# First transfers cut small, three first weight chunks split in halves, and the memory squares moved off GpSimd

## Chip, cores and metric

The kernel runs on all 8 cores of one Trainium2 chip, one program per core. The time is in device microseconds of the slowest core. No core talks to another; core c holds one of eight sample sequences and repeats most of the prompt's work.

## What is computed

Two layers of a decoder step. Cut to what the change touches:

```python
h  = rmsnorm(x, norm1[0])                 # x: 512 prompt + 8 sample tokens, 1024 wide
z  = h @ conv_w_in[0]                     # 12 chunks of 128 columns for the GLU, 2 for the memory queries
u  = z[..., :768] * sigmoid(z[..., 768:1536])   # then a causal depthwise conv of width 31
kv = rmsnorm(mem, mem_norm[0]) @ w_mem_kv[0]    # 256 memory tokens -> keys and values
qm = rmsnorm(z[..., 1536:] by head, mem_q_norm[0])
# memory attention, LayerNorm, output projection, SwiGLU; then a forgetting-attention layer
```

## The kernel before, in words

Every engine runs a program written out by hand, in order; semaphores join them. Each 128-column weight chunk (128 x 1024 float32) lands in one of four `raw` slots, ScalarE rounds it to fp32r (`hi_to`, L1022, into `wH`), VectorE subtracts to get the rest (`lo_to`, L456, into `wL`), and TensorE forms three products high x high, high x low, low x high with the activations, which are split the same way (`aH`, `aL`). There are three slots of `wH` and `wL`, so chunk n waits until chunk n - 3 is used (`w_used`).

Chunks go in the order 0 and 1 (memory queries, `C_QM`), 2 and 3 (first convolution pair, `C_CONV[0]`), 4 to 7 (memory keys and values, `C_MEM[0]`), 8 and 9 (second pair), and so on. The norm of x is not applied ahead of the products: the sum of squares of x is gathered beside them (squares L1073, sums L502 in `rb`), brought to all partitions by a product with ones (`sum_squares`, L1465), and its inverse root `r0` (Sqrt L1078, reciprocal L505) multiplies the results afterwards (`tmp` at L508, `glu` at L534).

The opening, in the order of each engine:

- SyncE issues chunk 0, a quarter of x, all of `params`, chunk 1, the other quarters of x, chunks 2 and 3, memory (`memT`, two halves), the convolution history, and then each chunk as a raw slot is free.
- ScalarE: split 0, then for each of 8 slices of x the scaled rounding `aH` (L1070) and the square (L1073), with chunk 1 after the first; chunk 2; Sqrt L1078 with its table load; chunks 3 and 4; memory slices `mH` (L1034).
- VectorE: the low halves of the same (`aL` L494, `lo_to` L456), the sums, chunks 2 and 3; then it waits for the root, takes the reciprocal, scales the queries, and goes on with chunks 4 and 5, the memory slices (`memory_lo`, L469) and `glu(0)`.
- TensorE: chunks 0 and 1 slice by slice (L1500), the sum, chunk 2, chunk 3, `head_sums`, memory chunks 4 to 7 (L1454) with `memory_sums` ahead of the last, chunk 8.
- GpSimd: once x and memory are in, it squares the memory and adds it up (`msq`, L2065 and L2068), then issues four loads of sample keys and values (L2071, L2072), then builds the diagonal weights of convolution pair 0 (`diagonals(0)`, L2056). `diagonals(1)` waits until TensorE is done with `taps(0)`.

`glu(c)` on VectorE (L534, a Tanh of ScalarE at L1085, L536, L540) ends with `u_done`; TensorE waits for `u_done` of pair c before it begins pair c + 1 of the accumulators. After `glu(0)` VectorE splits 6 and 7, does `finish_head(0)` (reciprocal L513), `memory_norm` (L623), splits 8 and 9, taps, split 10 and `memory_kv`. Ahead of split 8 ScalarE takes the Sqrt of `memory_sums` (L1144).

Of the kernel before, what the change touches and what calls it, by code (L numbers as in the profile page):

```python
# [18 lines left out]
ALU = mybir.AluOpType  # L19
# [70 lines left out]
Q_AHEAD = {C_Q + 1: 6, C_Q + 3: 7, C_Q + 5: 8}  # L90
NC_LO = 32
# [71 lines left out]
def build(nc):  # L163
# [20 lines left out]
    with ExitStack() as ctx:  # L184
# [195 lines left out]
        x_in = [sem(f"x_in{i}") for i in range(4)]  # L380
# [60 lines left out]
        def _(dve):  # L441
# [47 lines left out]
            link(nc.vector.memset(rb[:], 0.0))  # L489
            lo_to(C_QM)  # L490
            dve.wait_ge(ev("params_in"), 16)
            for j in range(KD):
                dve.wait_ge(vH_done, j + 1)
                nc.vector.scalar_tensor_tensor(out=aL[:, j], in0=xT[:, j], scalar=vec[:, V_N1 + j:V_N1 + j + 1], in1=aH[:, j].bitcast(F32),  # L494
                                               op0=ALU.mult, op1=ALU.subtract).then_inc(a_ready, 1)
                if j == 0:
                    lo_to(C_QM + 1)
                else:
                    dve.wait_ge(sq_done, j)
                    if j > 1:  # L500
                        dve.wait_ge(sq_added, j - 1)
                    nc.vector.tensor_tensor(rb[:], rb[:], sq[:, (j - 1) % 2], ALU.add).then_inc(sq_added, 1)  # L502
            lo_to(C_CONV[0] + 1)
# [13 lines left out]
            def spread_queries():  # L517
# [7 lines left out]
                dve.wait_ge(ev("pages_in"), 16)  # L525
                nc.vector.tensor_scalar(idx[:], idx[:], float(PG), vec[:, V_PART:V_PART + 1], ALU.mult, ALU.add).then_inc(ev("idx_done"), 1)
# [54 lines left out]
            for s in range(SLOTS):  # L581
# [422 lines left out]
        def _(act):  # L1004
# [61 lines left out]
            hi_to(C_QM)  # L1066
            act.wait_ge(ev("params_in"), 16)
            for j in range(KD):
                act.wait_ge(x_in[j // 2], 16)
                nc.scalar.activation(aH[:, j], xT[:, j], ACT.Copy, scale=vec[:, V_N1 + j:V_N1 + j + 1]).then_inc(vH_done, 1)  # L1070
                if j >= 2:
                    act.wait_ge(sq_added, j - 1)
                nc.scalar.activation(sq[:, j % 2], xT[:, j], ACT.Square).then_inc(sq_done, 1)  # L1073
# [53 lines left out]
            for s in range(SLOTS):  # L1127
# [3 lines left out]
                if s == 0:  # L1131
                    memory_hi(0, 0)
                    for z in range(MP):
                        head_square(z)
                    memory_hi(0, 1)
# [280 lines left out]
        def _(pe):  # L1416
# [41 lines left out]
            def sum_squares(r, bank):  # L1458
# [3 lines left out]
                sources = (rb[:],) if r else (rb[:], sq[:, (KD - 1) % 2])  # L1462
                for n, src in enumerate(sources):
                    for h in range(2):
                        mm = nc.tensor.matmul(ps[:, bank + h, 0:HT], ones, src[:, h * HT:(h + 1) * HT], start=(n == 0), stop=(n == len(sources) - 1))  # L1465
# [26 lines left out]
            for k in range(KD):  # L1492
                pe.wait_ge(a_ready, k + 1)
                for z in range(MP):
                    if k == 0:
                        pe.wait_ge(lo_done, C_QM + z + 1)
                    s = (C_QM + z) % SLOTS_W
                    for n, (weights, a) in enumerate(((wH, aH), (wH, aL), (wL, aH))):
                        for h in range(2):
                            mm = nc.tensor.matmul(ps[:, 2 * QM_SLOT[z] + h, 0:HT], weights[s][:, k * P:(k + 1) * P], a[:, k, h * HT:(h + 1) * HT],  # L1500
                                                  start=(k == 0 and n == 0), stop=(k == KD - 1 and n == 2))
                    if k == KD - 1:
                        mm.then_inc(w_used, 1)
            sum_squares(0, 2)


# [70 lines left out]
            for s in range(SLOTS):  # L1577
# [9 lines left out]
                if part == 0:  # L1587
                    if c:
                        pe.wait_ge(u_done, c)
                    product(C_CONV[c], 0, aH, aL, 0, KD, True, True)  # L1590
# [385 lines left out]
        def _(sp):  # L1976
# [34 lines left out]
            def x_part(i):  # L2011
                sp.dma_start(xT[:, 2 * i:2 * i + 2], dram["x_T"][:, 2 * i:2 * i + 2]).then_inc(x_in[i], 16)

            load_to(C_QM)
# [3 lines left out]
            x_part(1)  # L2018
            x_part(2)
            x_part(3)  # L2020
# [25 lines left out]
        def _(pool):  # L2046
# [13 lines left out]
            for i in range(4):  # L2060
# [5 lines left out]
            for n, half in enumerate((4, 2, 1)):  # L2066
                pool.wait_ge(step("memory_norm", "squares")[0], n + 1)
                nc.gpsimd.tensor_tensor(msq[:, 0:half], msq[:, 0:half], msq[:, half:2 * half],  # L2068
                                        ALU.add).then_inc(step("memory_norm", "squares")[0], 1)
# [3 lines left out]
            pool.wait_ge(ev("consts0_in"), 16)  # L2073
            diagonals(0)
# [204 lines left out]
```

## Time and profile before

| | |
|---|---|
| median of 3 runs | 913.61 us (912.32 to 913.88) |
| profiled execution | 912.13 us |
| its span, slowest core (core 3) | 910.2 us |
| spans of the other cores | 899.4 to 907.9 us |
| TensorE busy | 866.3 us (95%) |
| VectorE, ScalarE, GpSimd busy | 552.1, 366.4, 92.1 us |
| bytes moved | 130.74 MB |

The span runs from the first to the last instruction of core 3; the execution's own time is 1.9 us more. A busy TensorE isn't one at its peak.

### The profile page before, as it was taken

What the parts mean: (1) busy time and instruction counts of PE and PEld (TensorE: products, weight loads), DVE (VectorE), ACT (ScalarE), POOL (GpSimd) and SP (SyncE); (2) the same over time, 40 slices, a digit from 0 to 9 for tenths busy, and PEclk for the clock granted to TensorE, in tenths of its full rate; (3) what the DMA queues carried; (4) which work ended last, traced back from release to release, by engine and by line L of the source; (5) the groups of instructions that cost most, each with busy time, mean ns of one, the idle gap of its engine ahead of it and who ended that gap; (6) DMA issues with size and microseconds to landing.
All of it is one profiled execution on the core that took longest, in us unless ns stands there. A gap on an engine that the chain in (4) does not pass through costs nothing.

```text
span 910.2 us, 15669 instructions; the slowest of 8 cores (899.4 to 910.2 us)
## 1 busy us (share of the span) xinstructions
PE 866.3 (95%) x6717; PEld 745.1 (82%) x6717; DVE 552.1 (61%) x717; ACT 366.4 (40%) x542; POOL 92.1 (10%) x97
## 2 busy tenths in 40 slices
PE   3998999989999999999999999999999988889998
PEld 3986767569999999999999999999988754445554
DVE  5898767677654444444444434435438875489987
ACT  5643332266532222222222223223445222488775
POOL 0600002200000000000000000001342060000000
PEclk9999999999999999999999999999999997999999
DMA  9643433533433333333232232323859377399993
GB/s 252 181 137 108 134 100 85 102 88 94 116 93 95 93 94 93 89 88 89 91 91 85 81 110 82 89 90 86 286 163 295 107 221 243 118 292 302 334 325 122
DMA packets 38733, 130.74 MB, mean 144 GB/s; under 512 B 6736, under 2 KB 6928, under 8 KB 38408
## 3 DMA queue, kind: packets, MB, share of 16 engines
q1 hardware_dynamic: 34264, 111.61, 40.9%
q0 software_dynamic: 4256, 16.87, 6.7%
q10 hardware_dynamic: 144, 1.25, 0.4%
q8 instruction: 53, 0.87, 0.4%
q14 instruction: 16, 0.13, 0.1%
HBM read 118.45 MB, written 4.75 MB: 135 GB/s over the span
## 4 chain that ended last, share of the span: by engine, by line
PE 76%; DVE 12%; ACT 6%; issue 3%; DMA 1%; another core or an unknown queue 1%; SPq 0%; DVEq 0%; ACTq 0%
PE ps L1430 49%; PE ps L1442 6%; PE ps L1702 5%; PE ps L1644 4%; PE ps L1518 3%; ACT wH L1022 3%; DVE wL L456 3%; DVE rb L743 2%; PE ps L1500 1%; DMA raw<-w_conv 1%; PE ps L1454 1%; PE ps L1858 1%; DVE rb L513 1%; PE ps L1554 1%
## 5 line engine op out<-in xcount | busy, mean ns | idle before, releaser
L456 DVE TENSOR_TENSOR wL<-raw,wH 128x1024 fp32r<-128x1024 f32 (+1 forms) x144 | 175.1, 1219 | 145.8 <-ACT wH L1022 139.7
L1022 ACT ACTIVATE wH<-raw 128x1024 fp32r<-128x1024 f32 (+1 forms) x144 | 148.0, 1032 | 168.6 <-PE ps L1430 141.3
L1430 PE MATMUL ps<-aH,wH 128*128 128x260 f32 x992 | 202.6, 285 | 3.7 <-DVE u_all L540 2.6
L1430 PE MATMUL ps<-aH,wL 128*128 128x260 f32 x992 | 200.5, 284 | 0.0
L1430 PE MATMUL ps<-aL,wH 128*128 128x260 f32 x992 | 200.0, 283 | 0.0
L1430 PEld LDWEIGHTS ps<-aH,wH 128*128 128x128 f32 x992 | 153.7, 189 | 8.4 <-DVE u_all L540 3.4
L1430 PEld LDWEIGHTS ps<-aH,wL 128*128 128x128 f32 x992 | 153.5, 189 | 0.0
L1430 PEld LDWEIGHTS ps<-aL,wH 128*128 128x128 f32 x992 | 153.1, 189 | 0.0
L1430 PE MATMUL ps<-gH,wH 128*128 128x260 f32 x352 | 71.0, 283 | 0.0
L1430 PE MATMUL ps<-gH,wL 128*128 128x260 f32 x352 | 70.7, 282 | 0.0
L1430 PE MATMUL ps<-gL,wH 128*128 128x260 f32 x352 | 70.7, 282 | 0.0
L456 DVE TENSOR_TENSOR wL<-raw_late,wH 128x1024 fp32r<-128x1024 f32 x50 | 61.1, 1223 | 13.4 <-ACT wH L1022 12.9
L1022 ACT ACTIVATE wH<-raw_late 128x1024 fp32r<-128x1024 f32 x50 | 52.9, 1060 | 17.7 <-PE ps L1442 13.2
L1430 PEld LDWEIGHTS ps<-gL,wH 128*128 128x128 f32 x352 | 54.4, 188 | 0.0
L1430 PEld LDWEIGHTS ps<-gH,wL 128*128 128x128 f32 x352 | 54.2, 188 | 0.0
L1430 PEld LDWEIGHTS ps<-gH,wH 128*128 128x128 f32 x352 | 54.1, 188 | 0.0
L706 DVE TENSOR_TENSOR tmp<-ps,rb 128x520 f32<-128x520 f32 x22 | 15.4, 700 | 58.6 <-PE ps L1430 58.6
L1224 ACT ACTIVATE gH<-tmp 128x520 fp32r<-128x520 f32 x22 | 14.1, 639 | 76.2 <-DVE tmp L709 76.2
L2105 POOL DMA_INDIRECT page<-k_pool,idx x16 | 17.5, 1094 | 243.2 <-PE ps L1430 207.2
L1442 PE MATMUL ps<-wH,fH 128*72 128x512 f32 x88 | 35.2, 401 | 2.3 <-DVE wL L456 1.6
L1442 PE MATMUL ps<-wH,fL 128*72 128x512 f32 x88 | 34.7, 394 | 0.0
L1442 PE MATMUL ps<-wL,fH 128*72 128x512 f32 x88 | 34.6, 393 | 0.0
(365 smaller groups left out, 1293.5 us busy)
## 6 DMA issues: line engine op xcount, KB each, us to landing
raw<-w_gu SPq DMA_DIRECT2D x56, 512.0 KB
raw_late<-w_gu SPq DMA_DIRECT2D x32, 512.0 KB, 8.3
raw<-w_dn SPq DMA_DIRECT2D x24, 512.0 KB
raw<-w_out SPq DMA_DIRECT2D x15, 512.0 KB
raw<-w_conv SPq DMA_DIRECT2D x14, 512.0 KB
raw_late<-w_dn SPq DMA_DIRECT2D x14, 512.0 KB, 11.4
shifted<-u_all SPq DMA_DIRECT2D x88, 72.4 KB, 2.1
raw<-w_mem SPq DMA_DIRECT2D x8, 512.0 KB
```

The source lines that it names most:

```text
L456: nc.vector.tensor_tensor(wL[s][:, 0:size], loaded_at(c)[0], wH[s][:, 0:size].bitcast(F32), ALU.subtract).then_inc(lo_done, 1)
L513: link(nc.vector.reciprocal(rb[:], rb[:]))
L706: nc.vector.tensor_tensor(halves(tmp[:, f % 2]), acc(2 * (f % 2) + 1), halves(rb[:]), ALU.mult).then_inc(ur_done, 1)
L743: link(nc.vector.reciprocal(rb[:], rb[:]))
L1022: nc.scalar.activation(wH[s][:, 0:size], source, ACT.Copy).then_inc(hi_done, 1)
L1224: nc.scalar.activation(gH[:, f], tmp[:, f % 2], ACT.Copy).then_inc(gH_done, 1)
L1430: mm = nc.tensor.matmul(ps[:, 2 * slot + h, 0:HT], weights[s][:, w], a[:, k0 + k, h * HT:(h + 1) * HT], start=(first and k == 0 and n == 0 ...
L1442: mm = nc.tensor.matmul(ps[0:TQ, bank, 0:size], a[:, k0 + k], weights[s][:, at_:at_ + size], start=(first and k == 0 and n == 0), stop=(la ...
L1518: mm = nc.tensor.matmul(ps[LANES * g:LANES * g + LANES, 4, :], diag[:, m, g, :], src[:, g, SHIFTS * m:SHIFTS * m + SEQ], start=(m == 0), s ...
L1644: mm = nc.tensor.matmul(ps[:, 2 * (j % 2) + h, 0:HT], weights[s][:, k * P:(k + 1) * P], a[:, n, h * HT:(h + 1) * HT], start=(n == 0 and i ...
L1702: mm = nc.tensor.matmul(ps[0:rows, v_bank(h, t), 0:VH], a[:, k, t0:t0 + rows], weights[c % SLOTS_W][:, kk * VH:(kk + 1) * VH], start=(k == ...
L2105: pool.indirect_dma_start(out=buffer, out_offset=None, in_=pool_rows, in_offset=bass.IndirectOffsetOnAxis(ap=idx[:, n:n + 1], axis=0)).the ...
```

## The change

Small first transfers: x comes in five parts of 1, 1, 2, 2, 2 slices, `params` in two parts (84 columns first, the constants for transposes and sums later), chunks 0, 1, 2 in halves, first halves ahead of most of x. ScalarE and VectorE split the three chunks by halves (`first_hi`, `first_lo`). TensorE takes slices 0 to 4 of x for all three chunks in turn, then slices 5 to 7 chunk by chunk. The sum of squares is complete in `rb` before the product with ones, which goes into spare columns of three banks. ScalarE squares the memory, VectorE adds it up, between chunk 5 and `glu(0)`. Chunks 3 and 4 and the first two memory slices are split ahead of the root. GpSimd's sample loads follow `consts0`, and `diagonals(0)` waits for the root.

```diff
+FIRST, HALF = 3, CHUNK // 2
+X_PARTS = ((0, 1), (1, 2), (2, 4), (4, 6), (6, 8))
+SUM_W = 512 - T // 2
...
@@ VectorE
-            link(nc.vector.memset(rb[:], 0.0))
-            lo_to(C_QM)
+            def first_lo(h):
+                for c in range(FIRST):
+                    n = slice(HALF * h, HALF * (h + 1))
+                    dve.wait_ge(*((hi_done, c + 1) if h else (hi_half, c + 1)))
+                    nc.vector.tensor_tensor(wL[c][:, n], raw[:, c, n], wH[c][:, n].bitcast(F32), ALU.subtract).then_inc(lo_done if h else lo_half, 1)
...
                 if j == 0:
-                    lo_to(C_QM + 1)
-                else:
...
-                    nc.vector.tensor_tensor(rb[:], rb[:], sq[:, (j - 1) % 2], ALU.add).then_inc(sq_added, 1)
-            lo_to(C_CONV[0] + 1)
+                    first_lo(0)
+                elif j == KD // 2 - 1:
+                    first_lo(1)
+                if j >= 2:
+                    add_square(j - 1)
+            add_square(KD - 1)
+            split[0] = FIRST
+            lo_to(C_MEM[0])
+            memory_lo(0, 0)
             dve.wait_ge(norm_root, 1)
...
-                        memory_lo(0, 0)
+                        lo_to(C_MEM[0] + 1)
                         memory_lo(0, 1)
+                        for n, half in enumerate((4, 2, 1)):
+                            dve.wait_ge(step("memory_norm", "squares")[0], n + 1)
+                            nc.vector.tensor_tensor(msq[:, 0:half], msq[:, 0:half], msq[:, half:2 * half],
+                                                    ALU.add).then_inc(step("memory_norm", "squares")[0], 1)
@@ ScalarE
                 if j == 0:
-                    hi_to(C_QM + 1)
-            hi_to(C_CONV[0])
+                    first_hi(0)
+                else:
+                    square(j - 1)
+                    if j == KD // 2 - 1:
+                        first_hi(1)
...
+            square(KD - 1)
+            split[0] = FIRST
+            memory_square(0)
+            hi_to(C_CONV[0] + 1)
+            memory_square(1).then_inc(step("memory_norm", "squares")[0], 1)
+            hi_to(C_MEM[0])
+            memory_hi(0, 0)
             act.wait_ge(ss_ready, 1)
-            nc.scalar.activation(halves(r0[:]), acc(1), ACT.Sqrt, bias=eps, scale=1.0 / D).then_inc(norm_root, 1)
-            hi_to(C_CONV[0] + 1)
+            nc.scalar.activation(r0[:, 0:2 * SUM_W].rearrange("p (a n) -> p a n", a=2), ps[:, 4:6, HT:512], ACT.Sqrt, bias=eps, scale=1.0 / D)
+            nc.scalar.activation(r0[:, 2 * SUM_W:T], ps[:, 6, HT:HT + T - 2 * SUM_W], ACT.Sqrt, bias=eps, scale=1.0 / D).then_inc(norm_root, 1)
+            hi_to(C_MEM[0] + 1)
...
@@ TensorE
-            sum_squares(0, 2)
+            for k in range(KD - 3):
+                pe.wait_ge(a_ready, k + 1)
+                for c in range(FIRST):
+                    if k == 0:
+                        pe.wait_ge(lo_half, c + 1)
+                    elif k == KD // 2:
+                        pe.wait_ge(lo_done, c + 1)
+                    first_product(c, k)
+            for c in range(FIRST):
+                for k in range(KD - 3, KD):
+                    pe.wait_ge(a_ready, k + 1)
+                    first_product(c, k)
+            pe.wait_ge(sq_added, ADDED[1])
+            pe.wait_ge(ev("rest_in"), 16)
+            for bank in range(4, 7):
+                at_ = SUM_W * (bank - 4)
+                width = min(SUM_W, T - at_)
+                mm = nc.tensor.matmul(ps[:, bank, HT:HT + width], ones, rb[:, at_:at_ + width], start=True, stop=True, skip_group_check=True)
+            mm.then_inc(ss_ready, 1)
...
-                    else:
-                        pe.wait_ge(norm_root, 1)
@@ SyncE
             x_part(0)
-            sp.dma_start(vec[:], dram["params"]).then_inc(ev("params_in"), 16)
-            load_to(C_QM + 1)
...
+            sp.dma_start(vec[:, 0:V_IDENT], dram["params"][:, 0:V_IDENT]).then_inc(ev("params_in"), 16)
+            for c in range(FIRST):
+                half(c, 0)
+            for i in (1, 2):
+                x_part(i)
+            for c in range(FIRST):
+                half(c, 1)
+            for i in (3, 4):
+                x_part(i)
+            sp.dma_start(vec[:, V_IDENT:N_VEC], dram["params"][:, V_IDENT:N_VEC]).then_inc(ev("rest_in"), 16)
@@ GpSimd
-            for i in range(2):
-                pool.wait_ge(mem_in[i], 16)
-            nc.gpsimd.tensor_tensor(msq[:], memT[:], memT[:], ALU.mult).then_inc(step("memory_norm", "squares")[0], 1)
...
             pool.wait_ge(ev("consts0_in"), 16)
+            pool.wait_ge(norm_root, 1)
             diagonals(0)
```

## Rows read from the trace of the kernel before

**Rows 1.** Chain that ended last, core 3: start us, us, what.
```profile
30.89 11.51 PE ps L1430 x96
...
75.31 2.41 DVE sq L536
...
78.62 7.54 PE ps L1430 x48
```

**Rows 2.** ScalarE in order of time, core 3: start us, us, line, operation.
```profile
11.60 0.73 ACT L1070 ACTIVATE aH<-xT,vec 128x520 fp32r<-128x520 f32 x1 [5.03 <-DMA vec<-params]
...
25.32 1.28 ACT L1078 ACT_TABLE_LOAD   x1
30.92 0.69 ACT L1078 ACTIVATE r<-ps,vec 128x520 f32<-128x520 f32 x1 [4.32 <-PE ps L1465]
31.52 2.00 ACT L1022 ACTIVATE wH<-raw 128x1024 fp32r<-128x1024 f32 x2
33.41 0.90 ACT L1034 ACTIVATE mH<-memT,vec 128x256 fp32r<-128x256 f32 x2
...
52.28 0.26 ACT L1144 ACTIVATE stat<-ps,vec 128x2 f32<-128x2 f32 x1 [3.12 <-PE ps L1472]
```

**Rows 3.** VectorE in order of time, core 3.
```profile
22.32 0.75 DVE L494 SCALAR_TENSOR_TENSOR aL<-xT,vec,aH 128x520 fp32r<-128x520 f32 x1
...
23.72 0.76 DVE L494 SCALAR_TENSOR_TENSOR aL<-xT,vec,aH 128x520 fp32r<-128x520 f32 x1
...
25.33 4.30 DVE L456 TENSOR_TENSOR wL<-raw,wH 128x1024 fp32r<-128x1024 f32 x1 [0.24 <-ACT wH L1022]
32.60 1.72 DVE L456 TENSOR_TENSOR wL<-raw,wH 128x1024 fp32r<-128x1024 f32 x1 [2.96 <-ACT wH L1022]
34.24 3.39 DVE L505 RECIPROCAL r<-r 128x520 f32<-128x520 f32 x1
...
44.37 0.69 DVE L534 TENSOR_TENSOR sq<-ps,r 128x520 f32<-128x520 f32 x1
...
47.60 2.36 DVE L456 TENSOR_TENSOR wL<-raw,wH 128x1024 fp32r<-128x1024 f32 x2
...
54.06 2.34 DVE L456 TENSOR_TENSOR wL<-raw,wH 128x1024 fp32r<-128x1024 f32 x2
```

**Rows 4.** TensorE in order of time, core 3.
```profile
13.24 0.80 PE L1500 MATMUL ps<-aH,wH 128*128 128x260 f32 x2 [13.24 <-DVE aL L494]
...
28.97 1.04 PE L1465 MATMUL ps<-rb,vec 128*128 128x260 f32 x4
...
78.62 0.50 PE L1430 MATMUL ps<-aH,wH 128*128 128x260 f32 x2 [2.58 <-DVE u_all L540]
```

**Rows 5.** Core 3, 18 to 22 us; last three: granted clock, DMA share, GB/s.
```profile
18.00:22.00 4.00, 4.00 (x24) 4.00 (x24) 3.92 (x7) 3.79 (x7) 0.56 (x1) 1.00 1.00 278
```

**Rows 6.** GpSimd and VectorE in order of time: core 3, then core 0 (74.44, 74.41).
```profile
24.45 4.10 POOL L2065 TENSOR_TENSOR msq<-memT 128x2048 f32<-128x2048 f32 x1 [5.30 <-DMA memT<-mem_T]
28.63 6.29 POOL L2068 TENSOR_TENSOR msq<-msq 128x1024 f32<-128x1024 f32 x3
...
75.19 1.95 POOL L2056 TENSOR_TENSOR diag<-cst 128x1024 f32<-128x1024 f32 x1 [9.52 <-PE ps L1524]
...
74.44 2.50 POOL L2056 TENSOR_TENSOR diag<-cst 128x1024 f32<-128x1024 f32 x1 [9.66 <-PE ps L1524]
...
74.41 0.70 DVE L536 SCALAR_TENSOR_TENSOR sq<-sq,r 128x520 f32<-128x520 f32 x1 [0.70 <-ACT sq L1085]
```

**Rows 7.** Stretches of TensorE: us, busy, granted clock; core 3, then core 0.
```profile
80.00:81.00 1.00, 1.00 (x6) 0.50 0.38 95
...
184.00:186.00 2.00, 1.48 (x4) 0.61 0.87 344
```

**Rows 8.** All cores: span and mean granted clock.
```profile
core 3: 910.2 us, clock 0.988
...
core 6: 907.9 us, clock 0.991
```

More of the change, by code:

```diff
@@ L379, in build @@
         vchain, achain = sem("vchain"), sem("achain")
-        x_in = [sem(f"x_in{i}") for i in range(4)]
+        x_in = [sem(f"x_in{i}") for i in range(len(X_PARTS))]
+        half_in = [sem(f"half_in{c}") for c in range(FIRST)]
+        hi_half, lo_half = sem("hi_half"), sem("lo_half")
         mem_in = [sem(f"mem_in{i}") for i in range(2)]
@@ L1064, in head_norm, with first_hi, square @@
                 nc.scalar.activation(halves(rb[:]), ps[:, 4:6, 0:HT], ACT.Sqrt, bias=eps_q).then_inc(head_root, 1)
-            hi_to(C_QM)
+            def first_hi(h):
+                for c in range(FIRST):
+                    n = slice(HALF * h, HALF * (h + 1))
+                    act.wait_ge(raw_in[c] if h else half_in[c], 16)
+                    nc.scalar.activation(wH[c][:, n], raw[:, c, n], ACT.Copy).then_inc(hi_done if h else hi_half, 1)
+            def square(j):
+                if j >= 2:
+                    act.wait_ge(sq_added, max(j - 1, 1))
+                nc.scalar.activation(sq[:, j % 2], xT[:, j], ACT.Square).then_inc(sq_done, 1)
@@ L1461, in sum_squares @@
                 pe.wait_ge(sq_done, KD * (r + 1))
[L1462 to L1465, printed above, removed]
+                for h in range(2):
+                    mm = nc.tensor.matmul(ps[:, bank + h, 0:HT], ones, rb[:, h * HT:(h + 1) * HT], start=True, stop=True)
                 mm.then_inc(ss_ready, 1)
@@ L1489, in head_sums, with first_product @@
                 mm.then_inc(hn_ready, 1)
-            for k in range(KD):
+            def first_product(c, k):
+                slot = (QM_SLOT + (0,))[c]
+                for n, (weights, a) in enumerate(((wH, aH), (wH, aL), (wL, aH))):
+                    for h in range(2):
+                        mm = nc.tensor.matmul(ps[:, 2 * slot + h, 0:HT], weights[c][:, k * P:(k + 1) * P], a[:, k, h * HT:(h + 1) * HT],
+                                              start=(k == 0 and n == 0), stop=(k == KD - 1 and n == 2))
+                if k == KD - 1:
+                    mm.then_inc(w_used, 1)
+            for k in range(KD - 3):
                 pe.wait_ge(a_ready, k + 1)
-                for z in range(MP):
+                for c in range(FIRST):
                     if k == 0:
[L1496 to L1503, printed above, removed]
-            sum_squares(0, 2)
+                        pe.wait_ge(lo_half, c + 1)
[13 more added lines that the diff above has]
+            mm.then_inc(ss_ready, 1)
             def taps(c):
@@ L2011, in x_part, with half @@
             def x_part(i):
-                sp.dma_start(xT[:, 2 * i:2 * i + 2], dram["x_T"][:, 2 * i:2 * i + 2]).then_inc(x_in[i], 16)
-            load_to(C_QM)
-            x_part(0)
-            sp.dma_start(vec[:], dram["params"]).then_inc(ev("params_in"), 16)
-            load_to(C_QM + 1)
-            x_part(1)
-            x_part(2)
-            x_part(3)
+                k = slice(*X_PARTS[i])
+                sp.dma_start(xT[:, k], dram["x_T"][:, k]).then_inc(x_in[i], 16)
+            def half(c, h):
+                n = slice(HALF * h, HALF * (h + 1))
+                sp.dma_start(raw[:, c, n], chunk(c)[:, n]).then_inc(raw_in[c] if h else half_in[c], 16)
+            x_part(0)
+            sp.dma_start(vec[:, 0:V_IDENT], dram["params"][:, 0:V_IDENT]).then_inc(ev("params_in"), 16)
[3 more added lines that the diff above has]
+                x_part(i)
+            for c in range(FIRST):
+                half(c, 1)
+            for i in (3, 4):
+                x_part(i)
+            sp.dma_start(vec[:, V_IDENT:N_VEC], dram["params"][:, V_IDENT:N_VEC]).then_inc(ev("rest_in"), 16)
+            loaded[0] = FIRST
             load_to(C_CONV[0] + 1)
@@ L2059, in _ @@
             pool.dma_start(idx[:], dram["pages"]).then_inc(ev("pages_in"), 16)
-            for i in range(4):
+            for i in range(len(X_PARTS)):
                 pool.wait_ge(x_in[i], 16)
             pool.dma_start(cst0[:], dram["consts0"]).then_inc(ev("consts0_in"), 16)
-            for i in range(2):
-                pool.wait_ge(mem_in[i], 16)
-            nc.gpsimd.tensor_tensor(msq[:], memT[:], memT[:], ALU.mult).then_inc(step("memory_norm", "squares")[0], 1)
[L2066 to L2069, printed above, removed]
             for l in range(2):
```

24 lines of the change are left out of this document (14 added, 10 removed).

## The prediction

> **What bounds the kernel now.** TensorE is busy for 95% of the span, so I read the chain that ended last first: what it says of the stretch the change touches. Until 78.6 us it keeps leaving TensorE. TensorE starts at 13.24 us [rows 4], when data are in, split and rounded; from 30.89 on it runs at full speed, 96 products in 11.51 us, 0.12 us each [rows 1]. From 45 to 78 us the chain is nearly all VectorE: `glu(0)`, splits, three reciprocals of 3.4 us, the memory heads, `glu(1)`. TensorE then waits for `u_done` of pair 1 and begins the next pair at 78.62, after 2.58 us of waiting [rows 4]. Behind that the chain is TensorE's again, so a microsecond won at 78.62 is a microsecond of the span. What has to be asked of each edit is what it does to VectorE at `glu(0)` (44.37) [rows 3], and from there to `glu(1)`.
>
> Next I read the engines in order of time. Two places show VectorE held by GpSimd. Split 2 takes 4.30 us where splits take 1.2: it begins at 25.33, while the memory square of GpSimd runs from 24.45 to 28.55, and ends 1.1 us after it [rows 3, 6]. Split 3 takes 1.72 and ends at 34.3, so the reciprocal begins at 34.24 although the root was there at 31.61 [rows 2, 3]: 2.6 us lost. And in `glu(1)` of core 3 the operation L536 takes 2.41 us instead of 0.70: `diagonals(1)` had begun 0.12 us ahead of it [rows 1, 6]. In core 0 L536 began 0.03 us ahead of the diagonals and took 0.70 [rows 6]. So that one is a race, lost in core 3. After it TensorE's clock stood at half (1.2 GHz) for some time [rows 7], and the 48 products from 78.62 took 7.54 us instead of 5.75 [rows 1]: 1.8 us more.
>
> **The change, part by part.** Everything is counted for core 3.
>
> *Transfers.* DMA is full until about 26 us [rows 5], so bytes in order set the landings. `params` landed at 11.6 with 1270 KB issued up to it [rows 2], memory at 24.45 with 5390 KB plus 277 of GpSimd's [rows 6]: 4.5 MB in 12.85 us, 350 GB/s. After the change x slices 2 and 3 have 1850 KB up to them: 13.3 us. The first slice, the first `params` and the first half chunk are 560 KB: 11.6 scaled by their bytes is 5.1, and 11.6 less the other 710 KB at that rate is 9.5. With two roundings behind them (2 us) TensorE starts at 7 to 11.5, I take 9, instead of 13.24. But little of that is kept: it must wait for slice 2.
>
> *When the three chunks end.* From x slice 2, VectorE has a fixed amount of work: its own `aL` ends at 14.8, then five more `aL` and sums at 1.40 us a pair (22.32 to 23.72) [rows 3] and three half splits, 1.9 us: the last `aL` is done at 23.7, 24.2 with the crossings between engines. It was 24.48. So x is ready no sooner. But 42 products of 144 are left then, not the rest of chunks 0 and 1 and all of chunk 2: 24.2 + 42 x 0.12 = 29.2, where the same three chunks ended at 36.6 (30.89 plus half of 11.51). TensorE's own sum from 9 on, with 29 products at twice the time while it is slow, as after any start so far (0.80 us for the pair at 13.24) [rows 4], is 20.7 us: 29.7, about the same (bounds 27.7 and 32.2). The product with ones has half the columns: 1.92 us (28.97 to 30.89) [rows 4] becomes 0.96, to 30.2.
>
> *The root.* Here ScalarE comes late. Its last square waits for a sum behind the last `aL`: 24.2 + 0.7 + 0.6 = 25.5. Behind it stand, ahead of the Sqrt, two memory squares and chunks 3 and 4 (1.0 each by the pair of 2.00), two memory slices (0.80 to 0.90), and then the table load of 1.28, which so far lay in an idle time of 4.3 us [rows 2]: 25.5 + 4.0 + 0.9 + 1.3 = 31.7. The Sqrt in two pieces takes 0.9: the root is there at 32.5, 0.9 later than before (31.61). Chunk 4 must be in by 28.5. By bytes it lands at 27.7 to 29.2, the later if the 1 MB of sample loads of GpSimd, which no longer stand behind its sums, goes ahead of it. If more is ahead, each microsecond past 28.5 is one lost.
>
> *VectorE to glu(0).* Reciprocal at 32.6 instead of 34.24, 1.6 sooner. From there to `glu(0)` it was 10.13 us. Split 4 and two memory slices (2.0) have gone ahead; three sums of memory squares come in, of 1024, 512 and 256 elements: the row nearest to the first is a split (1.2), to the second L534 (0.69), the third about 0.45: 2.35. So 10.5, and `glu(0)` at 43.1 instead of 44.37: 1.25 us, 1.5 with the wait for Tanh, whose table load now ends before it is needed. `diagonals(0)` now runs under the reciprocal: in the old trace it began at 34.24 with GpSimd's sums still running to 34.9 [rows 3, 6], and was not held, so I count nothing; held for the 1.95 us of the diagonals it would be that much later, which is inside C.
>
> *The new hole.* Memory chunks 4 and 5 on TensorE follow `head_sums`, at about 38.3, and take 2.8 us each (12 products of 512 columns at 0.12 per 260): 43.9. Chunk 6 waits for its split, which comes after `glu(0)`: it ended at 48.8 (47.60 and half of 2.36) [rows 3] and will end at 47.2. TensorE idles 3.4 us there, where core 3 had no wait. In the old trace the idle time of 2.58 ahead of 78.62 [rows 4] was followed by half clock, and so was one that ended after 184 us in core 0 [rows 7]. I take it that it falls. The price is that of 78.62, 1.8 us on TensorE, or 0. VectorE feels it through `memory_sums`: the Sqrt L1144 begins at 52.28, split 8 high is done a microsecond later, at 53.5, and VectorE takes it at 54.06 [rows 2, 3]. So 0.6 of the delay is free. With 1.4 of the 1.8 ahead of the sums, VectorE is 0.8 later; bounds 0 and 2.1 (a slow stretch over all of chunk 6).
>
> *The race.* It goes by the shifted copies, which SyncE issues when chunk 7 is used. If TensorE is delayed by the hole and VectorE is spared 0.6 of it, `diagonals(1)` comes 0.6 later against L536, and VectorE, 0.12 late in core 3, is first. That gives 1.7 us on L536 and, as TensorE then idles under 1 us, the 1.8 of the half clock.
>
> *Sum.* All cores: 1.5 - 0.8 = 0.7. Core 3: 0.7 + 1.7 + 1.8 = 4.2, so 906.0 of 910.2. Core 6 stands next with 907.9 [rows 8] and gets 0.7 to 1.5: about 906.8. The slowest core falls by 3.4; I take 3.2. Against the profiled execution (912.13 us, span 910.2, 1.9 around it) that is 908.9; against the median of the runs, 913.61, it is 910.4. Edits at nothing: `memset` of `rb`, five more issues on SyncE (DMA, full at this time [rows 5], is behind them; without that cover every later landing moves by their length, which is case D), the later `params` constants, which are wanted at 29 us only.
>
> On the small pieces there is a rule that speaks against this. The Trainium skill (DMA: Bandwidth & Descriptors, Anatomy of one DMA) gives each DMA a fixed 2.0 us besides its bytes, and under Bandwidth asks for 1 MiB per DMA. By an estimate from that page, the five additional DMAs, one after another, would hold the opening up by 10 us. No row here shows transfers one after another: DMA is full with several queued.
>
> **The rivals.**
>
> *A. As summed: 910.4* (908.5 to 911.8). Chance 0.45.
>
> *B. The clock doesn't fall in the hole.* For it: the hole is near other full-speed work. Then the common gain is 1.5, but TensorE isn't delayed against VectorE, the race stands as before, and some core loses it: 913.6 - 1.8 = 911.8, with 0.5 either way. Chance 0.22.
>
> *C. The opening only changes places.* The root is late: chunk 4 at 30 instead of 28.5, or x slice 2 a microsecond later. The common gain of 0.7 becomes -0.8 to 0, the race is won or not: 912.9 (912 to 914). For it: 0.9 of the root's time is lost to ScalarE's queue even in my own sum. Chance 0.23.
>
> *D. Slower.* The transfers in halves move slower than their bytes, as the rule above would have it: if the third part of x lands at 17 instead of 13.3, the last `aL`, ScalarE's queue behind it and the root are 3.7 later, and nothing covers that: -3.7 + 0.7 = -3.0 on the common part, 916.6 at most, 915 with the race won. It decides from 1.8 + 0.7 = 2.5 us of extra time on, if the race is not won. Against it: with pieces of 238 to 520 KB queued DMA was at its full share [rows 5]. Chance 0.10.
>
> **How the numbers follow.** No change that can be told is within 0.2%, 1.8 us: 911.8 to 915.4. Faster: all but a little of A (0.43), two thirds of B (0.14), little of C (0.03): 0.60. Slower: 0.07 of D and 0.02 of C, 0.09. The same: 0.31. The range goes from the best of A, with the race won everywhere and no loss in the hole (908), to the middle of C and D: 914.2.
>
> **What would show it.** First product at 7 to 11.5; last `aL` near 24.2; the three chunks done near 29.2; Sqrt L1078's successor beginning at 31.7, right behind its table load; reciprocal at 32.6; `glu(0)` at 43.1; a wait of some 3.4 us ahead of chunk 6 with half clock after it; L536 of `glu(1)` at 0.70 in nearly every core, and the third pair beginning near 76 in core 3. Wrong if chunk 4 lands past 29, or if L536 still takes 2.4 us in the slowest core.

## The result, and the profile after

The changed kernel takes **915.34 us** (median of 20 runs, 913.58 to 920.21) against 913.27 us for the kernel before (median of 20, 910.8 to 919.55): ratio 1.0029, 95% interval 1.0016 to 1.0041. It is slower by 0.29%. The forecast was 910.4 us (908.0 to 914.2); the time lies outside its range. The profiled execution took 915.78 us, its span 913.9 us in core 3, where before it was 910.2 [rows 8]. Some executions have a die at a lower granted clock and run some per cent longer (in the first four experiments cores 0 to 3 of every execution): ratios leave them out, the core means below leave out core spans over 920 us, and those four experiments are judged by cores 4 to 7.

First the cores of the profile after, then TensorE of core 3 in order of time, with the idle time before a row and what ended it in brackets. These answer to [rows 8], [rows 1] and [rows 4].

```profile
core 3: 913.9 us, clock 0.985
core 6: 900.5 us, clock 0.992
core 7: 911.5 us, clock 0.983
```

```profile
9.10 0.77 PE L1541 MATMUL ps<-aH,wH 128*128 128x260 f32 x2 [9.10 <-DVE wL L499]
...
29.17 0.44 PE L1541 MATMUL ps<-aH,wH 128*128 128x260 f32 x2
29.44 0.44 PE L1541 MATMUL ps<-aL,wH 128*128 128x260 f32 x2
29.71 0.44 PE L1541 MATMUL ps<-aH,wL 128*128 128x260 f32 x2
29.97 1.35 PE L1563 MATMUL ps<-rb,vec 128*128 128x252 f32 x6
...
41.36 1.28 PE L1533 MATMUL ps<-sq,vec 128*128 128x260 f32 x4 [4.15 <-ACT sq L1080]
...
80.25 0.80 PE L1477 MATMUL ps<-aH,wH 128*128 128x260 f32 x2 [2.54 <-DVE u_all L559]
```

TensorE starts 4.1 us sooner than in [rows 4] and has the three chunks done at 29.97. Then it loses all of it: it stands for 4.15 us ahead of the head sums at 41.36, where the kernel before had no such wait, its granted clock is at half (1.2 GHz) from 42.4 to 45.4 us behind that wait, and the next pair begins at 80.25 instead of 78.62 [rows 4]. ScalarE of the same core says why; it answers to [rows 2].

```profile
26.40 1.04 ACT L1115 ACTIVATE msq<-memT 128x1024 f32<-128x1024 f32 x1
32.35 1.06 ACT L1045 ACTIVATE wH<-raw 128x1024 fp32r<-128x1024 f32 x1 [4.90 <-DMA raw<-w_mem]
33.31 0.90 ACT L1057 ACTIVATE mH<-memT,vec 128x256 fp32r<-128x256 f32 x2
34.23 1.28 ACT L1125 ACT_TABLE_LOAD   x1
35.52 0.68 ACT L1125 ACTIVATE r<-ps,vec 128x504 f32<-128x504 f32 x1
```

ScalarE idles 4.90 us for the landing of chunk 4. Behind it in the queue stand two memory slices, the table load and the Sqrt, and the sum of squares that the Sqrt needs had been ready since 31.3. In VectorE's order the same delay runs on to `glu(0)`; this answers to [rows 3].

```profile
33.44 1.23 DVE L461 TENSOR_TENSOR wL<-raw,wH 128x1024 fp32r<-128x1024 f32 x1 [5.68 <-ACT wH L1045]
34.58 0.88 DVE L474 SCALAR_TENSOR_TENSOR mL<-memT,vec,mH 128x256 fp32r<-128x256 f32 x2
36.41 3.40 DVE L523 RECIPROCAL r<-r 128x520 f32<-128x520 f32 x1 [0.95 <-ACT r L1126]
...
46.89 0.69 DVE L553 TENSOR_TENSOR sq<-ps,r 128x520 f32<-128x520 f32 x1
...
77.61 1.73 DVE L555 SCALAR_TENSOR_TENSOR sq<-sq,r 128x520 f32<-128x520 f32 x1 [0.70 <-ACT sq L1133]
```

Core 6 is the control within the same execution: there alone the chunk was in by 28.09 us, the reciprocal came at 32.1, `glu(0)` at 42.61, and its span is the shortest of the eight, 900.5 us. The span of a single core proves little, though: in cores 1 and 2 `glu(0)` came at 47.10 and 47.45, and their spans are 903.6 and 902.2 us. Over the 137 cores of all profiles whose span is under 920 us, a microsecond later at `glu(1)` goes with 1.1 us more of span, with wide scatter (correlation 0.4). ScalarE of core 6:

```profile
27.14 1.04 ACT L1115 ACTIVATE msq<-memT 128x1024 f32<-128x1024 f32 x1
28.09 1.04 ACT L1045 ACTIVATE wH<-raw 128x1024 fp32r<-128x1024 f32 x1
29.03 0.89 ACT L1057 ACTIVATE mH<-memT,vec 128x256 fp32r<-128x256 f32 x2
29.95 1.28 ACT L1125 ACT_TABLE_LOAD   x1
31.24 0.68 ACT L1125 ACTIVATE r<-ps,vec 128x504 f32<-128x504 f32 x1
```

What filled the DMA engines stands with GpSimd and SyncE of core 3. The sample loads, in the kernel before at 34.87 to 36.50 us behind the memory sums, are issued from 20.18:

```profile
19.62 0.57 POOL L2130 DMA_DIRECT2D cst<-consts  x1 [17.64 <-DMA xT<-x_T]
20.18 0.54 POOL L2132 DMA_DIRECT2D ksT<-mem_kT  x1
...
21.76 0.54 POOL L2133 DMA_DIRECT2D vs<-mem_v  x1
36.52 1.97 POOL L2124 TENSOR_TENSOR diag<-cst 128x1024 f32<-128x1024 f32 x1 [14.22 <-ACT r L1126]
```

```profile
16.32 11.79 SPq L2066 DMA_DIRECT2D raw<-w_mem  x4
```

And by stretches of time (length, busy time and number of instructions of the five engines, granted clock, DMA share, GB/s), DMA is full until 32 us, where in the kernel before it had fallen to a share of 0.23 at 26 us:

```profile
20.00:22.00 2.00, 2.00 (x18) 2.00 (x17) 1.95 (x4) 1.85 (x4) 2.00 (x5) 0.86 1.02 308
22.00:24.00 2.00, 2.00 (x18) 2.00 (x17) 1.72 (x3) 1.09 (x3) 0.30 (x1) 0.81 1.03 371
28.00:30.00 2.00, 2.00 (x18) 2.00 (x17) 0.00 (x0) 0.00 (x0) 0.00 (x0) 0.81 0.96 310
30.00:32.00 2.00, 2.00 (x14) 1.85 (x13) 0.00 (x0) 0.00 (x0) 0.00 (x0) 0.86 0.94 289
32.00:34.00 2.00, 2.00 (x19) 2.00 (x18) 0.56 (x1) 1.65 (x3) 0.00 (x0) 1.00 0.36 147
```

Theory L from here on: the sample loads (1 MB) get ahead of chunk 4's bytes, and everything queued behind it on ScalarE is late by as much. Chunk 4 was converted at 30.0 to 33.3 us in seven cores. In core 6 the loads were early too (19.57 us, and chunk 4 issued at 17.25), and the chunk came all the same: early loads delay it in most cores, not in all.

### The profile page after: what moved, and what is told of

Its sections match the earlier page's. It is cut to its first block, busy times and chain, and to the rows that moved or that the text cites. A ratio compares the mean times of both kernels' runs of the same rounds, so it can differ in the third digit from the quotient of the medians.

```text
span 913.9 us, 15677 instructions; the slowest of 8 cores (900.5 to 913.9 us)
## 1 busy us (share of the span) xinstructions
PE 867.6 (95%) x6715; PEld 745.8 (82%) x6715; DVE 550.0 (60%) x722; ACT 369.8 (40%) x548; POOL 81.8 (9%) x93
## 4 chain that ended last, share of the span: by engine, by line
PE 74%; DVE 11%; ACT 6%; DMA 5%; issue 3%; POOL 1%; POOLq 0%; SPq 0%; DVEq 0%; ACTq 0%
PE ps L1477 48%; PE ps L1489 6%; PE ps L1760 5%; PE ps L1702 4%; PE ps L1578 3%; ACT wH L1045 3%; DVE wL L461 3%; DMA page<-v_pool,idx 2%; DMA raw<-w_mem 2%; DVE rb L766 1%; PE ps L1501 1%; DMA xT<-x_T 1%; PE ps L1916 1%; DVE rb L531 1%; PE ps L1614 1%
## 5 line engine op out<-in xcount | busy, mean ns | idle before, releaser
L461 DVE TENSOR_TENSOR wL<-raw,wH 128x1024 fp32r<-128x1024 f32 (+1 forms) x141 | 167.7, 1193 | 145.0 <-ACT wH L1045 142.9
L1045 ACT ACTIVATE wH<-raw 128x1024 fp32r<-128x1024 f32 (+1 forms) x141 | 145.0, 1033 | 168.1 <-PE ps L1477 141.1
L1477 PE MATMUL ps<-aH,wH 128*128 128x260 f32 x976 | 199.4, 286 | 3.6 <-DVE u_all L559 2.5
L1477 PE MATMUL ps<-aH,wL 128*128 128x260 f32 x976 | 197.2, 284 | 0.0
L1477 PE MATMUL ps<-aL,wH 128*128 128x260 f32 x976 | 196.9, 283 | 0.0
L1477 PEld LDWEIGHTS ps<-aH,wH 128*128 128x128 f32 x976 | 151.4, 189 | 8.3 <-DVE u_all L559 3.4
L1477 PEld LDWEIGHTS ps<-aH,wL 128*128 128x128 f32 x976 | 151.0, 189 | 0.0
L1477 PEld LDWEIGHTS ps<-aL,wH 128*128 128x128 f32 x976 | 150.7, 189 | 0.0
L1489 PE MATMUL ps<-wH,fL 128*72 128x512 f32 x88 | 34.7, 394 | 0.0
```

Of the source, the lines that this page charges most:

```text
L461: nc.vector.tensor_tensor(wL[s][:, 0:size], loaded_at(c)[0], wH[s][:, 0:size].bitcast(F32), ALU.subtract).then_inc(lo_done, 1)
L1045: nc.scalar.activation(wH[s][:, 0:size], source, ACT.Copy).then_inc(hi_done, 1)
L1477: mm = nc.tensor.matmul(ps[:, 2 * slot + h, 0:HT], weights[s][:, w], a[:, k0 + k, h * HT:(h + 1) * HT], start=(first and k == 0 and n == 0 ...
L1489: mm = nc.tensor.matmul(ps[0:TQ, bank, 0:size], a[:, k0 + k], weights[s][:, at_:at_ + size], start=(first and k == 0 and n == 0), stop=(la ...
```

## The experiments

The time is that of the slowest of eight cores, and it scatters. So there is a second measure, the core mean: the mean of the core spans over all runs and cores, less the same mean of the kernel before on the same chip, with a 95% interval from drawing runs anew. It says what happens to a typical core, not what the slowest does. Runs of one chip are compared first. Chip A had the first four runs below. Their times tell no two kernels apart: the slowest of cores 4 to 7 had a median of 911.1 us in the kernel before, 910.8 with late loads, 912.3 with the root first, 911.1 with the squares back, 910.1 in the old kernel with early loads (three runs). Their traces tell more. Times below are means over the eight cores of one profile; before: first reciprocal 32.35, `glu(0)` 43.15, `glu(1)` 72.54 us; after: 35.80, 46.29, 75.88.

**Late loads.**

```diff
-            (four sample loads)
             pool.wait_ge(ev("consts0_in"), 16)
             pool.wait_ge(norm_root, 1)
             diagonals(0)
+            (four sample loads)
```

> The changed kernel, with GpSimd's four sample loads (1 MB) issued behind diagonals(0) instead of at 20 us. Theory L (the loads, let go early by taking the squares off GpSimd, get ahead of memory chunk 4): chunk 4 is in by about 28.5 us instead of 30 to 33, ScalarE's Sqrt begins near 31.8, the reciprocal near 32.6 instead of 34 to 37, glu(0) near 43.2; the time falls by 3 to 4 us against the changed kernel, to a ratio of about 0.998 to the kernel before. Theory S (chunk 4 is late because its raw slot comes free only when both halves of chunk 0 are split, at 16 us instead of 8): chunk 4 still lands after 31 us and the time stays within 1 us of the changed kernel, ratio 1.002 to 1.003.

ScalarE of core 3, then TensorE of the same core:

```profile
27.40 1.06 ACT L1045 ACTIVATE wH<-raw 128x1024 fp32r<-128x1024 f32 x1 [0.54 <-DMA raw<-w_mem]
28.36 0.90 ACT L1057 ACTIVATE mH<-memT,vec 128x256 fp32r<-128x256 f32 x2
29.28 1.28 ACT L1125 ACT_TABLE_LOAD   x1
30.72 0.68 ACT L1125 ACTIVATE r<-ps,vec 128x504 f32<-128x504 f32 x1 [0.16 <-PE ps L1563]
```

```profile
46.37 0.51 PE L1501 MATMUL ps<-wH,mH 128*128 128x512 f32 x1 [3.11 <-DVE wL L461]
46.72 0.40 PE L1501 MATMUL ps<-wL,mH 128*128 128x512 f32 x1
...
47.92 0.63 PE L1501 MATMUL ps<-wH,mL 128*128 128x512 f32 x1
```

Chunk 4 is in at 27.4 to 29.7 us, and the Sqrt now waits for the sum, not for ScalarE. The first reciprocal is at 32.57 and `glu(0)` at 43.06. For the trace L is shown: nothing but the loads was moved. But those are the old kernel's values (32.35, 43.15), not better ones; and the hole ahead of chunk 6, 3.1 us, is there, with 0.63 us a product behind it instead of 0.39. What TensorE lost in the opening shows in the Sqrt: its mean start is 31.69 us with late loads and 29.01 in the kernel before, and only VectorE, which is now free when the root comes, makes that up.

**The root first**: the Sqrt ahead of chunk 4 and its memory slices, loads early as in the change.

```diff
-            hi_to(C_MEM[0])
-            memory_hi(0, 0)
             act.wait_ge(ss_ready, 1)
             (Sqrt)
+            hi_to(C_MEM[0])
+            memory_hi(0, 0)
(VectorE: the low halves of the same behind the reciprocal)
```

> The changed kernel, with the Sqrt ahead of chunk 4 and of the first memory slices on ScalarE, and these behind the reciprocal on VectorE; the loads stay early. Theory Q (what costs the time is that the root stands behind chunk 4 in ScalarE's queue, whatever makes the chunk late): Sqrt begins at 31.2, as soon as TensorE's sum is there, reciprocal at 32.2, but 2 us of splitting come back behind it, so glu(0) at 44.5 to 45; 2 to 3 us less than the changed kernel, ratio about 1.000. If the loss came from elsewhere (small pieces, the half clock on the memory chunks), the ratio stays at 1.003.

The reciprocal comes at 32.10, but `glu(0)` only at 44.52 and `glu(1)` at 75.07. The split of chunk 4 and two slices now stand between the two, and TensorE of core 3 waits longest of all ahead of chunk 6:

```profile
48.03 0.79 PE L1501 MATMUL ps<-wH,mH 128*128 128x512 f32 x1 [4.44 <-DVE wL L461]
```

Of 3.7 us won at the root 0.8 are left at `glu(1)`: the part of theory Q on the root and on `glu(0)` came as expected, its gain in time isn't shown.

**Squares back on GpSimd**, and the loads behind them, as in the kernel before; the new opening stays.

```diff
+            nc.gpsimd.tensor_tensor(msq[:], memT[:], memT[:], ALU.mult)
+            (three sums on GpSimd)
             (four sample loads)
```

> The changed kernel, with the memory squares and their sums back on GpSimd, and so the sample loads behind them; everything else stays. Theory L: chunk 4 in by 28.5, Sqrt not later than 32, 2.4 us of sums gone from VectorE; but VectorE's splits 3 and 4 meet GpSimd's squares again (1 to 3 us each, where it still waits for the root anyway), and diagonals(0) meets the work ahead of glu(0): glu(0) between 41 and 43, ratio 0.994 to 0.998. If moving the squares was what paid, this is slower than the changed kernel: ratio above 1.003.

VectorE of core 3:

```profile
26.00 5.57 DVE L461 TENSOR_TENSOR wL<-raw,wH 128x1024 fp32r<-128x1024 f32 x2 [2.29 <-ACT wH L1041]
31.49 2.39 DVE L474 SCALAR_TENSOR_TENSOR mL<-memT,vec,mH 128x256 fp32r<-128x256 f32 x2
33.80 3.39 DVE L523 RECIPROCAL r<-r 128x520 f32<-128x520 f32 x1
```

Two splits take 5.57 us instead of 2.4, and two slices 2.39 instead of 0.88, while GpSimd squares and sums. The reciprocal is late (34.98), yet `glu(0)` is at 43.14, 8.16 behind it instead of 10.49, since the 2.4 us of additions are gone from VectorE. `glu(1)` is at 72.49, and five cores of eight met the diagonals there. So moving the squares takes from VectorE ahead of `glu(0)` about what it gives. The gain expected in time doesn't show (cores 4 to 7: 911.1 us, as in the kernel before).

**The kernel before, with its loads at 20 us.**

> The kernel before, with only the four sample loads moved ahead of GpSimd's squares (at 19 us instead of 35). Chunk 4 is issued at 12 us here. Theory L: memory lands some 2 us later than 24.5 and chunk 4 later than before, but ScalarE wants it only at 32, so nothing is seen ahead of it; if ScalarE waits for chunk 4 here too, the loads alone do it.

`glu(0)` 42.39, `glu(1)` 72.71: no later than before (43.15, 72.54). Early loads harm only together with a root queued behind chunk 4; in the kernel before chunk 4 stands behind the Sqrt.

**Late loads, for their time**, twice (chip B, and chip B again later, here called B2).

> The changed kernel with the four sample loads issued behind diagonals(0) instead of at 20 us. An earlier look showed chunk 4 in at 27.4 to 29.7 us, glu(0) at 42.1 to 44.2 us in all cores, and glu(1) at 72.5 to 74.0 us; this run asks what that is worth in time. If the late chunk 4 is the whole of the loss (L), the 2.5 to 4 us that glu(0) gains in six cores come back at the end: ratio to the kernel before 0.998 to 1.000 (the changed kernel is at 1.0029). If the time is set by something that glu(0) doesn't carry (S: the hole ahead of chunk 6 opens again to 3 us as glu(0) comes earlier, and half clock follows it), the gain is 1 us or less: ratio 1.001 to 1.002.

> The changed kernel with late loads, for its time; the two earlier runs of it gave its trace, but their times scattered (912 to 915 us beside 911 to 916 us of the kernel before). If the loads ahead of chunk 4 are the whole loss (L), the ratio to the kernel before is 0.999 to 1.001; if only part of it (S), 1.001 to 1.002.

Ratios 1.000 (0.9951 to 1.0048) and 1.0011 (0.9969 to 1.0054): too wide to tell L from S. The core means stand +0.6 us (-0.4 to 1.6) and +0.9 us (0.2 to 1.5) against the kernel before. The control is the changed kernel, on chip C:

> The changed kernel as it is, as a measure for the others of this call, on one chip with them. If its ratio to the kernel before is a property of the two kernels, it is 1.002 to 1.004 again, with glu(0) at 44.5 to 48 us in most cores because chunk 4 lands at 32 to 33 us; on a chip whose transfers are quicker chunk 4 comes before 30 us and the ratio is 1.000 to 1.001.

Ratio 1.0029 (1.0007 to 1.0051), core mean **+3.6 us** (2.7 to 4.6), chunk 4 at 31.8 to 34.7 us in seven cores. ScalarE of its core 1:

```profile
33.74 1.06 ACT L1045 ACTIVATE wH<-raw 128x1024 fp32r<-128x1024 f32 x1 [5.71 <-DMA raw<-w_mem]
```

Late loads bring some 2.7 to 3.0 of the 3.6 us back, from chip to chip.

**Split 6 ahead of `glu(0)`**, additions behind it, with late loads; then also with GpSimd held; then with the additions where the change has them.

```diff
                         memory_lo(0, 3)
+                        lo_to(C_MEM[0] + 2)
```
```diff
                 if c:
                     pool.wait_ge(ov_ready, OV["taps", c - 1] + 1)
+                if c == 1:
+                    pool.wait_ge(u_done, 2)
```

> As the run with late loads, and the split of chunk 6 is put ahead of glu(0) on ScalarE and VectorE, the three additions of the memory squares behind glu(0) and the split of chunk 7. With late loads TensorE stood 3.0 to 3.2 us ahead of chunk 6 and then ran about 3 us at half clock in six of eight cores. If that hole is a loss of its own (H), it closes (under 0.3 us), the granted clock stays at 1.00 from 46 to 51 us, the second reciprocal comes 16 to 17 us behind the first instead of 19.2, glu(1) starts at 70 to 71.5 us, and the ratio to the kernel before is 0.995 to 0.998. If the hole was only slack that a later wait takes up (S), glu(1) stays at 72.5 to 74 us and the ratio at that of the run with late loads alone.

> As the run before this one (late loads, split 6 ahead of glu(0)), and GpSimd waits for glu(1) before diagonals(1), so that the two can't meet on the port that the 2.25 us instead of 0.70 of glu(1)'s second step showed. If the meeting costs what it shows (R), this is 1 to 2 us faster than without the hold wherever the slowest core had met it; if the meeting is spread over cores that aren't the slowest, under 0.5 us. If diagonals(1), some 5 us later, comes too late for the taps of channel 1 (T), TensorE waits ahead of those taps at about 88 us and it is 1 us or more slower.

> Late loads, split 6 ahead of glu(0), diagonals(1) held for glu(1), but the three additions of the memory squares stay where the changed kernel has them. With the additions behind glu(0), TensorE waited 1.67 us for them ahead of the memory sums and up to 1.86 us ahead of chunk 8, so the hole had only moved. If the additions were what filled it (A), both waits are under 0.3 us here, glu(0) is 11.5 to 11.8 us behind the reciprocal, the second reciprocal 17 us behind the first, glu(1) starts at 71 to 73 us, and the time is 1 to 2 us under that of the run with the additions moved. If a wait of about 1.5 us shows at another chunk (W), the time is the same within 0.5 us.

> Late loads, split 6 ahead of glu(0), the additions behind it, diagonals(1) held for glu(1), again, since its four undisturbed times (910.2, 910.7, 910.8, 923.2 us) were too few. If it beats both kernels (V), its ratio to the kernel before is 0.996 to 0.9985; if those three times were luck (N), 0.999 to 1.001.

H fails. The wait of 3.1 us ahead of chunk 6 is gone, but with the additions moved TensorE waits up to 1.68 us for the memory sums and up to 1.87 us ahead of chunk 8; with them in place it waits for the splits of chunks 6, 7 and 8. Core 0 of that run:

```profile
44.34 0.50 PE L1503 MATMUL ps<-wH,mH 128*128 128x512 f32 x1 [0.20 <-DVE wL L461]
48.47 0.51 PE L1503 MATMUL ps<-wH,mH 128*128 128x512 f32 x1 [0.78 <-DVE wL L461]
53.87 0.48 PE L1479 MATMUL ps<-aH,wH 128*128 128x260 f32 x2 [2.35 <-DVE wL L461]
```

The mean `glu(1)` is 73.3, 74.4, 73.3 and 73.5 us in the four, with first reciprocals at 33.1, 34.1, 33.0 and 33.1: always 40.2 to 40.4 behind it, where late loads alone have 40.5 to 41.1 and the kernel before has 40.2. VectorE has the same work from the root to `glu(1)` in any order; the hole was mostly its shadow. The second reciprocal (L531) begins 15.8 us behind the first in the kernel with late loads and in most cores with the split moved: the 19.2 of the expectation is where it ends. In the first of them all eight cores met the diagonals (1.70 to 2.44 us), with the hold none. Ratios: the hold with the additions moved 0.9973 (0.9884 to 1.0062) and 0.999 (0.9961 to 1.0019), with them in place 0.9988 (0.9969 to 1.0006); the one without hold has only two times that count, and no ratio. On chip B its core mean was +1.9 us (1.0 to 2.9) against -0.5 (-1.9 to 1.0) with the hold, 2.4 us apart (1.0 to 3.6), and no wait for late diagonals (T) shows.

The last two stand on chip C beside the control, and tell more than any comparison between chips: core mean -0.8 us (-1.4 to -0.1) with the additions in place and +0.3 (-0.4 to 0.9) with them moved, against +3.6 of the changed kernel as it is, whose ratio 1.0029 (1.0007 to 1.0051) has no overlap with 0.9988 (0.9969 to 1.0006). Late loads, split 6 ahead and the hold together win back 4.4 us (3.4 to 5.4) there. Where the additions stand changes nothing in the time (medians 912.0 and 911.9 us): W, and N.

**Whole first chunks**, late loads: each of the three first chunks in one transfer, ahead of x.

> As the run with late loads, but the three first chunks come in whole transfers ahead of x (as they do in the kernel before for two), with x in its five small pieces. This tells what the halves themselves give. If the opening pays through the early first product (O), the first product goes from 9 to 11 to 12.5 us and glu(0) and the time come 2 to 3 us later: ratio 0.002 to 0.003 above the run with late loads. If the landing of x and of the last bytes bounds the three chunks anyway (B), the sum of squares starts within 0.7 us of where it did (29.3 to 30.5 us) and the time is the same within 1 us.

First product at 9.1 to 11.4 us, last `aL` begun at 24.8 to 25.9 instead of 21.8 to 24.0, the sum of squares at 30.7 to 32.9 instead of 28.5 to 31.0, `glu(0)` at 44.91 instead of 43.71. Core mean +1.6 us (0.6 to 2.5) against +0.6 with halves, both on chip B: 1.0 us more (0.1 to 1.9). The halves are worth about 1 us, through x, whose last slice is split some 2.4 us sooner: between O and B.

**The hold on the changed kernel**, early loads; and **with late loads**.

> The changed kernel with early loads as it is, and only diagonals(1) held for glu(1). In its two looks 2 and 5 of 8 cores had met (1.7 to 2.3 us instead of 0.70). If the meeting is part of the loss (R), the ratio falls from 1.0029 to 1.001 to 1.002; if the late chunk 4 is all of it (L), it stays at 1.0025 to 1.0035.

> Late loads and the hold, nothing else. If the two losses add (A), the ratio is 0.998 to 0.9995 and equals that of the kernel before with the hold plus 0.5 to 1 us, since its first reciprocal comes 0.5 to 1 us later (32 to 34 us against 31 to 33.5). The split of chunk 6 moved ahead gave no earlier second reciprocal counted from the first, so this should match the run that has it (0.9988) within 1 us.

> Late loads and the hold on the changed kernel, again: its ratio was 0.9958 with an interval of 0.9923 to 0.9993, and its core spans stood 0.5 us under those of the kernel before on the average. If the ratio tells (V), 0.995 to 0.9975; if the average of the cores tells (M), 0.9985 to 1.0.

With early loads: ratio 0.9993 (0.9962 to 1.0025), core mean +1.9 us (1.2 to 2.6), `glu(1)` at 75.97, as late as ever. The control had +3.6 with six of eight cores in the meeting (1.73 to 2.34 us); held, no core met there. That fits R better than L, but it compares chip B2 with chip C. GpSimd and VectorE of core 3 show that the meeting isn't gone but moved:

```profile
79.30 2.23 POOL L2126 TENSOR_TENSOR diag<-cst 128x1024 f32<-128x1024 f32 x1 [11.38 <-DVE u_all L559]
```

```profile
77.56 0.70 DVE L555 SCALAR_TENSOR_TENSOR sq<-sq,r 128x520 f32<-128x520 f32 x1 [0.70 <-ACT sq L1133]
...
79.74 2.35 DVE L575 SCALAR_TENSOR_TENSOR yc<-u_all,cst,yc 128x512 f32<-128x512 f32 x1
```

A tap (L575) pays instead, 2.35 us where others take 0.75, and TensorE doesn't wait for it. With late loads too: ratio 0.9958 (0.9923 to 0.9993) on B2 and 1.0027 (0.9986 to 1.0069) on chip D, core means -0.5 (-1.3 to 0.3) and +0.2 us (-0.7 to 1.2). The first ratio wasn't borne out.

Three of these runs stand side by side on B2, and there each fault can be priced alone, in core means. With the hold, late loads are worth 2.4 us (1.4 to 3.4): +1.9 less -0.5. With late loads, the hold is worth 1.4 us (0.6 to 2.3): +0.9 less -0.5. Together that is 3.8, about the +3.6 of the control.

**The kernel before with the hold**, three times.

> The kernel before, and nothing but GpSimd's wait for glu(1) ahead of diagonals(1). In the kernel before, three of eight cores had the second step of glu(1) at 2.4 us instead of 0.70. If the meeting on the port costs the slowest core what it shows (R), the ratio is 0.997 to 0.999; if its cores aren't always the slowest, or the 1.7 us are made up (S), 0.999 to 1.0005. Were diagonals(1) now late for its taps (T), 1.001 or more.

> The kernel before with the hold, again: it was 0.9976 of the kernel before, interval 0.9959 to 0.9994. If that is real (V), 0.9965 to 0.9985 again; else (N) 0.999 to 1.0005.

> The kernel before with the hold, third time (0.9976, then 0.9999 with a wide interval), on one chip with the run beside it. If the opening of the changed kernel, rid of its two faults, is worth something (O), this is 1 us or more slower than the run beside it; if the opening's work is worth nothing (N), the two agree within 1 us, at 0.998 to 1.0.

Ratios 0.9976 (0.9959 to 0.9994) on chip C, 0.9999 (0.9955 to 1.0042) on B2, 1.0028 (0.999 to 1.0065) on D; core means -0.9, -0.1 and +0.3 us. The gain of the first wasn't found again, so no kernel here is shown to beat the one before. On chip D the two openings, both with the hold, stand side by side: 1.0027 and 1.0028, core means +0.2 and +0.3. The new opening without its two faults is worth nothing that these runs can tell. On chip C the old opening with the hold is, if anything, ahead in the slowest core (median 910.2 us, against 912.0 and 911.9 of the two with the new opening, split 6 ahead and the hold), though not in the core mean (-0.9 against -0.8 and +0.3).

## Why the prediction was wrong

*The step that failed* is the landing time of chunk 4, a term of the sum: "By bytes it lands at 27.7 to 29.2, the later if the 1 MB of sample loads of GpSimd ... goes ahead of it." It came at 32.35 in core 3, 3.2 us past the late end of that range, and past 32 in six cores of eight. That is the prediction's own sign of being wrong ("past 29"). Each microsecond past 28.5 was lost, as it had said: 3.8 at the reciprocal (36.41 for 32.6) and at `glu(0)` (46.89 for 43.1). Two things were wrong in that term. The rate of 350 GB/s came from a landing for which the queues emptied (share 0.23 right behind it); with chunks 5 and 6 and the loads queued too, 7.74 MB moved from 8 to 34 us, 298 GB/s, and in core 3 chunk 4 was complete only when the rest of the queue nearly was. And the sample loads were seen, but given 1.5 us, the width of the range, where 1 MB at the prediction's own 350 GB/s is 3.0; late loads brought 32.35 to 27.40 in core 3, 4.95 us. Why one core in eight kept its early landing stays open.

*C had the mechanism* ("The root is late: chunk 4 at 30 instead of 28.5") with a chance of 0.23, but its price stopped at 1.5 us; at the measured lateness it ends in D's range, at 915.3. *D's mechanism was wrong*: the first product came at 9.10, as forecast, and the last `aL` was done at 23.0 (22.26 and 0.76) instead of 24.2. It leaned on a rule, a fixed 2.0 us for each DMA (the Trainium skill, DMA: Bandwidth & Descriptors, Anatomy of one DMA; the page gives it for DMAs that GpSimd issues, and the small pieces here are SyncE's). Summed one after another that is an estimate of 10 us for five more DMAs, and this trace shows nothing of it: with them TensorE starts at 9.10 instead of 13.24.

*The sum was made on the wrong core.* Core 3's reciprocal at 34.24 [rows 3] was the latest of eight, and their mean was 32.35. Not because GpSimd cost the others less: the reciprocal began 3.0 to 3.7 us behind the Sqrt in every core, but the others' Sqrt began at 27.4 to 30.0 and core 3's at 30.92. The forecast of 32.6 is about the mean with late loads (32.57, 33.22 and 32.52 in three profiles), and is no gain for a mean core. "All cores +0.7" was therefore 0 at best, which chip D bears out. The step from the reciprocal to `glu(0)`, 10.5, was right in core 3: 10.48.

*The three chunks* ended at 29.97 instead of 29.2. The last `aL` didn't set that: TensorE ran without a gap from 9.10, so its own sum did, the 29.7 that the prediction had beside it. From 20.4 us on its granted clock was 0.81, with products 0.267 us a pair apart instead of 0.24, some 1.0 us in all. With the root waiting for chunk 4 it cost nothing.

*The hole* was 1.59 us in core 3 and 3.21 in core 0 instead of 3.4, since a late root delays TensorE ahead of it; with the root on time it was 3.0 to 3.2 in seven cores of the first profile with late loads. Half clock followed in core 0 (0.50 to 0.52 from 48 to 52 us), as reckoned, and not in core 6, behind an idle time of 3.09. Its price was partly VectorE's work in disguise.

*The race* was to be won nearly everywhere. Two cores lost it in this profile (core 3: 1.73, core 7: 2.25), six in that of the control, where three had in the kernel before. With all of core 3's events 3 us late its basis was gone.

What isn't settled: how the 0.29% of the slowest core divides between the two causes. In core means on one chip it is 2.4 us for the loads and 1.4 for the meeting, but the ratios, which go by the slowest core, are too wide to confirm the split.

## What to carry to other kernels

When an operation that waits for a landing is put ahead of the root of a chain, ask what else will be in the DMA queues by then, of other engines too: work moved off an engine lets the transfers queued behind it go sooner, and here 1 MB that had always left late held back the one transfer that mattered by 3 to 5 us in most cores. Take a rate only from a landing with as much queued behind it, and make the sum for a mean core besides the slowest. A stall on the fed engine that closes when work is reordered and opens again further on belongs to the feeding engine's total, not to the place.

## What was unexpected of the hardware

- The granted clock was 0.81, neither full (2.4 GHz) nor half, in all eight cores of the profile after from 24 to 30 us, with TensorE busy without a gap. DMA was full too, but that doesn't decide it: in the control, the same kernel with DMA just as full, it was 1.00 in all eight cores, and with late loads it was 0.81 in core 1 and 1.00 in core 3 of one profile. No run here shows what sets it.
- A chunk of 512 KB issued at 16.32 us wasn't complete until 32.3 in core 3, and one issued at 17.25 was complete by 28.1 in core 6 of the same execution, with the same transfers queued in both.
- A GpSimd product of 2 us that had begun first held a VectorE operation with two inputs by 1.0 to 1.8 us: 1.7 to 2.5 instead of 0.70 in L555, 2.35 instead of 0.75 in L575. When VectorE's began first it took its 0.70, and the product 2.2 to 2.5. The reciprocal wasn't held: 3.40 us in core 3, with the diagonals under it. Under GpSimd's longer square and sums two splits took 5.57 instead of 2.4.
